# A two-layer transformer kernel: modulation sums on contiguous operands, and a new order of loads and products in the mixer

## The chip, the cores and the metric

One Trainium2 chip, of which the kernel uses one core. The metric is the device time of one execution in microseconds (us).

## What is computed

Two layers, each a token mixer and a mixture of experts, on 256 tokens of width 1024, in float32. Both halves of a layer begin with a modulated norm, whose shift, scale and gate come from a vector c and a matrix of 1024 x 3072:

```python
def adaln(c, w, b):
    m = jax.nn.silu(c) @ w + b
    shift, scale, gate = jnp.split(m, 3, axis=-1)
    return shift[:, None, :], scale[:, None, :], gate[:, None, :]

for l in range(DEPTH):
    shift, scale, gate = adaln(c, ada_mix_w[l], ada_mix_b[l])
    h = rmsnorm(x, norm_mix_g[l]) * (1.0 + scale) + shift
    x = x + gate * token_mixer(h, ...)
    shift, scale, gate = adaln(c, ada_ffn_w[l], ada_ffn_b[l])
    h = rmsnorm(x, norm_ffn_g[l]) * (1.0 + scale) + shift
    x = x + gate * channel_mixer(h, ...)
return rmsnorm(x, final_g)
```

The token mixer projects h by w_in to q, k, v of a dilated attention with 12 heads (ya), to u of a pooling mixer (yb), to the latents cq, ckv and a rotary part kr of a latent attention with 8 heads (yc), and to three gates. It returns (sigmoid(ga) * (ya @ w_oa) + sigmoid(gb) * (yb @ w_ob) + sigmoid(gc) * (yc @ w_oc)) @ w_out. The channel mixer routes each token to 8 of 64 experts and adds a shared one.

## The kernel before

The program is written by hand for each engine: what each of TensorE, VectorE, ScalarE, GpSimd and the load queue SyncE does is a list in order, and semaphores tie the lists together. A wait therefore holds up all that stands behind it on its engine. `hybrid_trunk` runs a prologue, then a loop over the two layers with `mixer_block` and `experts_block`, with a barrier after each block.

**Modulation sums.** silu(c) @ w has one row, so VectorE does it. The weight arrives in 16 pieces of 128 x 1536 (`ada_source`, L163: partition p holds the rows 8p to 8p + 7, piece n is half n % 2 of row k = n // 2), and `ada_step` (L167) adds silu_c[:, k] times the piece to `ada_acc` [128, 3072]. `sum_columns` (L802) then has TensorE add up the 128 partitions: a stationary operand of 128 columns and a moving one of a single column of ones, 8 for the shift and 8 for the scale, and `sum_gate` (L810) does the gate by four instructions of 512 columns. The columns of tile k are those 8m + k, so a stationary operand has its elements eight apart:

```python
mm = pe.matmul(bank[0][:, part * KD + k:part * KD + k + 1],
               ada_acc[:, part * D + k:(part + 1) * D:KD], ones[:, 0:1], start=True, stop=True)
```

The prologue makes the first sums (ada_mix of layer 0) with a ring of 8 slots, loaded by SyncE (L201 to L206). Each mixer makes two more: ada_ffn of its layer in steps 0 to 15, spread over the projections, and ada_mix of the next layer in steps 16 to 31, one per unit of attention, with a ring of 2 slots that ScalarE loads (`load_ada`, L525). A load waits for the step two back (`ada_used`), and ScalarE issues load n + 2 behind the n-th projection that it takes out of PSUM. `take_sums` (L634) turns the sums into mod_a, mod_b and the gate row. A float32 product appears in the trace as two instructions.

**The mixer.** The norm is taken (`norm_act`, `norm_dve`), x is normalised into `xn` (L338), turned by TensorE into banks 2 to 5 (`turn_pe`, L326), and ScalarE writes hT = mod_a * x + mod_b, eight tiles of 128 x 256 (`modulate_act`, L341). The semaphore hT_ready counts once, behind the last tile. Then come the projections (`project`, L822) through banks 0 and 1 in turn; `take_projection` (L544) takes each out on ScalarE, and projection n waits until n - 2 is taken. Weights go through a ring of two slots, `wring`, in the order of `W_LOADS` (L92): load n is issued when the last projection of load n - 2 is done. Load 0 is issued by ScalarE at the start of the block, the others by SyncE behind ten small loads of constants. The list `first` (L449) holds two projections of u, two of the latents, and from the narrow load (160 columns) the last latent tile and kr (32 columns); `second` holds q/k (6), v (3), the latent q (3), k (4) and v (2). Between them TensorE sums the squares of the latents over the partitions (L872), VectorE computes their norm (L675 to L689) and ScalarE one root (L568). VectorE meanwhile computes the pooling (L655 to L671) and the rotary part (L693 to L705).

Behind `second` TensorE does, in this order: the pool products (L883), the column and gate sums (L890), the turn of q and kr (L893), for which ScalarE copies five results out of banks 2 and 3, and then the 20 units of attention (L907). A unit is a pair of heads and a block of 128 queries: scores (L921), softmax on VectorE and ScalarE, turn of p (L933), p times v (L946), and in 11 of the units one of the 12 gate projections. Behind attention come the last gate projection (L950), the turn of y (L952 to L957) when VectorE has scaled and added the heads with coefficients whose exponentials ScalarE computes (L613 to L615), the four groups of branch products (L960 to L972, weights w_o = w_oa, w_ob, w_oc), the turn of their mix, and w_out (L983).

**The experts.** x is normalised and turned again, and the router's logits are 16 products on hT (L1672), behind the last tile of hT. They go to bank 7. ScalarE takes the sigmoid (L1299), VectorE chooses the experts, and TensorE runs half of the shared expert meanwhile (L1693). Then 64 experts and more items for crowded ones are streamed.

## Time and profile before

| | |
|---|---|
| Median of 3 runs | 1896.93 us (1895.9 to 1898.85) |
| Profiled execution: its own time | 1893.28 us |
| Profiled execution: span in the trace | 1891.5 us |
| Busy share of the span | TensorE products 92%, weight loads 54%, VectorE 37%, ScalarE 31%, GpSimd 5% |
| Prologue, up to the barrier | 0 to 43 us |
| Layer 0: mixer / experts | 43 to 400 / 401 to 960 us |

The span is what lies between the first and the last instruction of the trace; the execution's own time has some 2 us more around it. A row in order of time gives the start, the duration of the whole group, the engine, the line of the kernel, the operation, output <- inputs with partitions x elements, how many instructions the group has, and in brackets how long the engine was idle before it and what released it. PEld is TensorE's loading of a stationary operand. PEclk in a window is the clock that TensorE was granted: 1.00 is 2.4 GHz, 0.50 is 1.2 GHz. DVE is VectorE, ACT ScalarE, PE TensorE, SPq the queue of SyncE.

### The profile page before, as it was taken

What the parts mean: (1) busy time and instruction counts of PE and PEld (TensorE: products, weight loads), DVE (VectorE), ACT (ScalarE), POOL (GpSimd) and SP (SyncE); (2) the same over time, 40 slices, a digit from 0 to 9 for tenths busy, and PEclk for the clock granted to TensorE, in tenths of its full rate; (3) what the DMA queues carried; (4) which work ended last, traced back from release to release, by engine and by line L of the source; (5) the groups of instructions that cost most, each with busy time, mean ns of one, the idle gap of its engine ahead of it and who ended that gap; (6) DMA issues with size and microseconds to landing.
All of it is one profiled execution on the core that took longest, in us unless ns stands there. A gap on an engine that the chain in (4) does not pass through costs nothing. (4 is left out here: it accounts for less than half of the span.)

```text
span 1891.5 us, 31834 instructions
## 1 busy us (share of the span) xinstructions
PE 1745.6 (92%) x11272; PEld 1026.3 (54%) x11272; DVE 702.3 (37%) x1785; ACT 589.3 (31%) x1363; POOL 91.9 (5%) x187
## 2 busy tenths in 40 slices
PE   0999999979999999999969999998899999999995
PEld 0786555445555545555558755543555555455553
DVE  7342464233333333333326226531523333333333
ACT  1101322022444444444411032200234444444442
POOL 3000000000000000000000000000000000000000
PEclk9999999879999999999969999998799999999997
DMA  7675564245999978999946646531779999699994
GB/s 307 218 270 186 203 244 151 89 185 229 393 421 422 422 298 322 423 423 422 379 153 220 242 172 239 198 113 45 317 287 416 422 423 385 236 419 423 421 422 198
DMA packets 115164, 556.04 MB, mean 294 GB/s; under 512 B 13312, under 2 KB 18432, under 8 KB 65152
## 3 DMA queue, kind: packets, MB, share of 16 engines
q1 hardware_dynamic: 103776, 500.33, 66.0%
q10 hardware_dynamic: 11296, 54.53, 7.9%
q8 instruction: 52, 0.85, 0.2%
q14 instruction: 40, 0.33, 0.1%
HBM read 553.78 MB, written 1.05 MB: 293 GB/s over the span
## 5 line engine op out<-in xcount | busy, mean ns | idle before, releaser
L1582 PE MATMUL bank<-w,xg 128*64 128x512 f32 x1280 | 292.2, 598 | 0.0
L1598 PE MATMUL bank<-w,gT 128*64 128x512 f32 (+1 forms) x1536 | 216.6, 482 | 2.3 <-ACT gT L1267 1.3
L838 PE MATMUL bank<-wring,m_hT 128*128 128x512 f32 x448 | 197.9, 595 | 0.0
L1362 DVE TENSOR_REDUCE w_slot<-spread 128x1 f32<-128x4 f32 x136 | 21.4, 157 | 430.0 <-ACT spread L1265 430.0
L1242 ACT ACTIVATE stage<-bank,mod_b,mod_a 128x256 f32 (+1 forms) x284 | 144.6, 561 | 94.8 <-PE bank L1646 93.7
L832 PE MATMUL bank<-m_hT,wring 128*128 128x256 f32 x672 | 153.9, 393 | 13.6 <-ACT m_hT L346 8.2
L1582 PEld LDWEIGHTS bank<-w,xg 128*64 128x64 f32 x1280 | 85.0, 136 | 148.6 <-issue 137.6
L177 DVE SCALAR_TENSOR_TENSOR ada_acc<-ada_ring,silu_c,ada_acc 128x1536 f32<-128x1536 f32 x70 | 125.9, 1816 | 87.8 <-DMA ada_ring<-in_ada_ffn_w 86.3
L1265 ACT ACTIVATE spread<-bank 128x260 fp32r<-128x260 f32 x136 | 52.7, 387 | 336.6 <-PE bank L1629 336.6
L1646 PE MATMUL bank<-onehot,xn_hi 128*128 128x256 f32 x568 | 155.5, 307 | 1.7 <-DVE onehot L1373 1.7
L1646 PEld LDWEIGHTS bank<-onehot,xn_hi 128*128 128x128 f32 x568 | 107.0, 188 | 86.9 <-issue 84.7
L832 PEld LDWEIGHTS bank<-m_hT,wring 128*128 128x128 f32 x672 | 132.7, 198 | 35.3 <-ACT m_hT L346 9.0
L1646 PE MATMUL bank<-onehot,xn_lo 128*128 128x256 f32 x568 | 140.7, 281 | 0.0
L838 PEld LDWEIGHTS bank<-wring,m_hT 128*128 128x128 f32 x448 | 83.3, 190 | 98.5 <-issue 98.1
L1368 DVE SCALAR_TENSOR_TENSOR y_l<-bank,w_slot,y_h 128x512 fp32r<-128x512 f32 (+1 forms) x136 | 87.1, 641 | 91.9 <-ACT y_h L1274 87.4
L1204 POOL COPY xg<-stage 128x256 f32 (+3 forms) x136 | 71.7, 528 | 980.3 <-PE bank L1582 582.4
L1612 PE MATMUL bank<-y_h,spread 64*128 64x256 f32 (+1 forms) x1088 | 115.0, 314 | 2.2 <-DVE y_l L1368 2.2
L1587 PE MATMUL bank<-w,xg 128*32 128x256 f32 x1792 | 108.6, 382 | 0.0
L1340 DVE TENSOR_TENSOR up_sum<-bank,odd_half 64x512 f32<-64x512 f32 (+1 forms) x136 | 78.0, 573 | 82.4 <-ACT odd_half L1252 82.4
L1646 PEld LDWEIGHTS bank<-onehot,xn_lo 128*128 128x128 f32 x568 | 107.5, 189 | 0.1
L1598 PEld LDWEIGHTS bank<-w,gT 128*64 128x64 f32 (+1 forms) x1536 | 62.9, 121 | 79.2 <-issue 52.3
L1274 ACT ACTIVATE y_h<-bank,w_slot 128x512 fp32r<-128x512 f32 (+1 forms) x136 | 81.8, 601 | 65.8 <-PE bank L1598 64.4
(306 smaller groups left out, 2024.3 us busy)
## 6 DMA issues: line engine op xcount, KB each, us to landing
w<-in_exp_w SPq DMA_DIRECT2D x384, 1024.0 KB, 13.6
wring<-in_w_in SPq DMA_DIRECT2D x22, 2048.0 KB, 9.4
ada_ring<-in_ada_ffn_w ACTq DMA_DIRECT2D x32, 768.0 KB, 4.9
ada_ring<-in_ada_mix_w ACTq DMA_DIRECT2D x32, 768.0 KB, 4.0
ada_ring<-in_ada_mix_w SPq DMA_DIRECT2D x16, 768.0 KB, 7.5
wring<-in_w_out SPq DMA_DIRECT2D x4, 2048.0 KB, 8.0
w<-in_sh_w SPq DMA_DIRECT2D x6, 1024.0 KB, 8.5
wring<-in_w_in ACTq DMA_DIRECT2D x2, 2048.0 KB, 9.8
```

Of the source, the lines that this page charges most:

```text
L177: ins = dve.scalar_tensor_tensor(acc, ring[:, n % slots], silu_c[:, k:k + 1], acc, ALU.mult, ALU.add)
L832: mm = pe.matmul(ps[:, j * T:(j + 1) * T], w[:, k, col + P * j:col + P * (j + 1)], hT[:, k], start=(k == 0), stop=(k == KD - 1))
L838: mm = pe.matmul(ps[:, 0:width], hT[:, k, blk * P:(blk + 1) * P], w[:, k, col:col + width], start=(k == 0), stop=(k == KD - 1))
L1242: ins = act.activation(to[:, k], at[:, j * 256:(j + 1) * 256].rearrange("p (a s) -> p a s", a=1), ACT.Identity, bias=g["mod_b"][:, 1, k:k ...
L1274: act.activation(y_h[:, 0:cols], y_bank[:, 0:cols], ACT.Copy, scale=w_slot[:, i.parity:i.parity + 1]).then_inc(S["y_hi"], 1)
L1340: dve.tensor_tensor(up_sum[:, 0:cols], up_bank[i.parity][0:WIDE, 0:cols], odd_half[:, 0:cols], ALU.add).then_inc(S["added"], 1)
L1368: dve.scalar_tensor_tensor(y_l[:, 0:cols], y_bank[:, 0:cols], w_slot[:, i.parity:i.parity + 1], y_h[:, 0:cols].bitcast(F32), ALU.mult, ALU ...
L1582: mm = pe.matmul(up_bank[i.parity][odd * WIDE:(odd + 1) * WIDE, :], xg[:, i.parity, k], w13[:, i.slot, :, k], start=first, stop=last)
L1587: mm = pe.matmul(up_bank[i.parity][rows, 0:FF], xg[:, i.parity, k, 0:NARROW], w13[:, i.slot, m, k], start=first, stop=last)
L1598: mm = pe.matmul(y_bank[part * w:(part + 1) * w, 0:cols], gT[:, i.parity, j * w:(j + 1) * w], w2[:, i.slot, j, cols * part:cols * (part + ...
L1612: mm = pe.matmul(acc[q][:, blk * 256:(blk + 1) * 256], spread[rows, i.parity, blk, 0:P], y[rows, 256 * n:256 * (n + 1)], start=False, stop ...
L1646: mm = pe.matmul(to[:, 256 * j:256 * (j + 1)], xs[:, blk, k], onehot[:, blk], start=(blk == 0 and xs is xn_hi), stop=(blk == TB - 1 and xs ...
```

## The change

Seven edits:

1. `ada_step`: the shift and scale parts of `ada_acc` are kept in tiles of 128 adjacent columns, so that `sum_columns` has contiguous stationary operands. VectorE reads the weight piece eight elements apart instead, and a step becomes two instructions. `ada_used` counts twice per step.
2. The narrow load of w_in goes first, and its two projections with it.
3. hT_ready counts once per tile. The first projection of the mixer and the first half of the router's products wait for each tile as they come to it; the logits move to bank 3.
4. The first q/k projection goes ahead of the sums of the latents' squares, and ScalarE's root behind three of the projections of `second`.
5. q is turned ahead of the pool products and the modulation sums. VectorE does modulation steps 14 and 15 behind the rotary part. The waits for VectorE's gate and for the pool results move from the start of attention to its second unit.
6. The w_ob products of the first two branch groups go ahead of the turn of y, which uses banks 2, 3 and 5. ScalarE takes the last gate projection ahead of the exponentials of the coefficients.
7. VectorE's blocks of modulation steps are cut at 0, 4, 9, 14, 16 instead of 0, 2, 6, 16.

```diff
-W_LOADS = [("w_in", COL_U, 512), ("w_in", COL_C, 512), ("w_in", COL_C + 512, 160)]
+W_LOADS = [("w_in", COL_C + 512, 160), ("w_in", COL_U, 512), ("w_in", COL_C, 512)]
...
-            acc = ada_acc[:, 1536 * half:1536 * (half + 1)]
-            if k == 0:
-                ins = dve.tensor_scalar(acc, ring[:, n % slots], silu_c[:, 0:1], None, ALU.mult)
+            columns = [ada_acc[:, D * part:D * (part + 1)].rearrange("p (k m) -> p k m", k=KD) for part in range(2)]
+            w = ring[:, n % slots]
+            if half == 0:
+                pieces = ((columns[0], w[:, 0:D].rearrange("p (m k) -> p k m", k=KD)),
+                          (columns[1][:, :, 0:P // 2], w[:, D:1536].rearrange("p (m k) -> p k m", k=KD)))
             else:
-                dve.wait_ge(used, n - 1)
-                ins = dve.scalar_tensor_tensor(acc, ring[:, n % slots], silu_c[:, k:k + 1], acc,
-                                               ALU.mult, ALU.add)
-            ins.then_inc(used, 1)
+                pieces = ((columns[1][:, :, P // 2:P], w[:, 0:512].rearrange("p (m k) -> p k m", k=KD)),
+                          (ada_acc[:, 2 * D:3 * D], w[:, 512:1536]))
+            if k > 0:
+                dve.wait_ge(used, 2 * (n - 1))
+            for acc, part in pieces:
+                if k == 0:
+                    ins = dve.tensor_scalar(acc, part, silu_c[:, 0:1], None, ALU.mult)
+                else:
+                    ins = dve.scalar_tensor_tensor(acc, part, silu_c[:, k:k + 1], acc, ALU.mult, ALU.add)
+                ins.then_inc(used, 1)
...
-                mm = act.activation(hT[:, k], banks[k // 2][:, (k % 2) * T:(k % 2 + 1) * T], ACT.Identity,
-                                    bias=mod_b[:, which, k:k + 1], scale=mod_a[:, which, k:k + 1])
-            mm.then_inc(S["hT_ready"], 1)
+                act.activation(hT[:, k], banks[k // 2][:, (k % 2) * T:(k % 2 + 1) * T], ACT.Identity,
+                               bias=mod_b[:, which, k:k + 1], scale=mod_a[:, which, k:k + 1]).then_inc(S["hT_ready"], 1)
...
-                act.wait_ge(S["ada_used"], n - ADA_SLOTS + 1)
+                act.wait_ge(S["ada_used"], 2 * (n - ADA_SLOTS + 1))
...
+            if n == len(first) + 3:
+                act.wait_ge(S["rstd_sq"], 1)
+                act.activation(rstd[:, :, 0], rstd[:, :, 1], ACT.Sqrt).then_inc(S["rstd_sq"], 1)
...
+        take_projection(len(projections) - 1)
         for qb in range(TB):
             act.wait_ge(S["coef_in"], qb + 1)
             act.activation(fac[:, 2 * qb], fac[:, 2 * qb], ACT.Exp).then_inc(S["coef_out"], 1)
-        take_projection(len(projections) - 1)
...
-                                   ada_acc[:, part * D + k:(part + 1) * D:KD], ones[:, 0:1], start=True, stop=True)
+                                   ada_acc[:, part * D + k * P:part * D + (k + 1) * P], ones[:, 0:1], start=True, stop=True)
...
+                        if n == 0:
+                            pe.wait_ge(S["hT_ready"], k + 1)
...
-        pe.wait_ge(S["proj_taken"], 5)
+        project(len(first))
+        pe.wait_ge(S["proj_taken"], len(first))
...
         for u in range(len(UNITS) + 2):
+            if u == 1:
+
+                pe.wait_ge(S["ada_bcast"], 2)
+                pe.wait_ge(S["mixed_taken"], 2)
...
         project(len(projections) - 1)
+        branch(1, 1)
+        pe.wait_ge(S["proj_taken"], len(projections))
+        branch(0, 1)
         pe.wait_ge(S["y_ready"], TB)
...
+            for br in ((0, 2) if n < 2 else (0, 1, 2)):
+                mm = branch(n, br)
             mm.then_inc(S["branch_ready"], 1)
...
+                if blk == 0:
+                    pe.wait_ge(S["hT_ready"], k + 1)
+                mm = pe.matmul(logits[:, blk * NE:(blk + 1) * NE], hT[:, k, blk * P:(blk + 1) * P], router_w[:, k],
```

The new `branch(n, br)` holds the products of branch br in group n, as in the loop before: w_oa has two, w_ob and w_oc four products of 512 columns each, into bank 3 * (n % 2) + br.

## Rows read from the trace of the kernel before

**Rows 1.** The page: busy time of each engine, share of the span, instructions.

```profile
PE 1745.6 (92%) x11272; PEld 1026.3 (54%) x11272; DVE 702.3 (37%) x1785; ACT 589.3 (31%) x1363; POOL 91.9 (5%) x187
```

**Rows 2.** Waits of TensorE: releaser, us in total, times, longest us.

```profile
PE bank L832 <- ACT m_hT L346: 8.2, 2, 4.2
...
PE bank L832 <- DMA wring<-in_w_in: 5.4, 2, 2.9
PE bank L955 <- DVE q_y L775: 5.1, 2, 2.5
```

**Rows 3.** In order of time, VectorE before layer 0: start us, us, instruction.

```profile
16.38 24.64 DVE L177 SCALAR_TENSOR_TENSOR ada_acc<-ada_ring,silu_c,ada_acc 128x1536 f32<-128x1536 f32 x14
```

**Rows 4.** One line's instructions: duration ns min/median/max, first and last start us, forms.

```profile
L174 DVE TENSOR_SCALAR ada_acc<-ada_ring,silu_c x10: 1009/1014/1393, 5.9 to 1134.4; 128x1536 f32<-128x1536 f32 x10
...
L338 DVE TENSOR_SCALAR xn_o<-x,small x4: 1134/1150/1154, 48.9 to 970.4; 128x1024 f32<-128x1024 f32 x4
...
L806 PEld LDWEIGHTS bank<-ones,ada_acc x128: 312/335/336, 43.3 to 1117.1; 128*128 128x128 f32 x128
...
L844 PEld LDWEIGHTS bank<-wring,m_hT x128: 190/190/338, 93.4 to 1088.6; 128*128 128x128 f32 x128
```

**Rows 5.** In order of time, front of layer 0's mixer, VectorE and ScalarE.

```profile
54.52 0.17 DVE L638 TENSOR_TENSOR mod_b<-bank,cols 128x8 f32<-128x8 f32 x1 [3.39 <-DMA cols<-in_ada_ffn_b]
...
55.91 2.85 ACT L346 ACTIVATE m_hT<-bank,mod_b,mod_a 128x256 f32<-128x256 f32 x6
...
112.53 0.60 ACT L550 ACTIVATE qk_t<-bank 128x512 f32<-128x512 f32 x1 [6.54 <-PE bank L832]
```

**Rows 6.** In order of time, the same stretch, TensorE.

```profile
58.81 15.94 PE L832 MATMUL bank<-m_hT,wring 128*128 128x256 f32 x64 [3.95 <-ACT m_hT L346]
...
76.31 17.43 PE L832 MATMUL bank<-m_hT,wring 128*128 128x256 f32 x80
93.58 3.98 PE L844 MATMUL bank<-wring,m_hT 128*128 128x32 f32 x32
...
103.72 16.54 PE L832 MATMUL bank<-m_hT,wring 128*128 128x256 f32 x68 [2.58 <-DMA wring<-in_w_in]
```

**Rows 7.** Windows: us, busy (instructions) per engine, PEclk, DMA share, GB/s.

```profile
97.40:100.20 2.80, 2.80 (x8) 2.26 (x9) 0.00 (x0) 0.22 (x1) 0.00 (x0) 0.51 1.00 394
...
199.30:202.30 3.00, 2.56 (x19) 1.72 (x17) 1.29 (x2) 2.13 (x4) 0.00 (x0) 1.00 0.00 0
```

**Rows 8.** The page: a DMA issue, KB each, median us from issue to landing.

```profile
wring<-in_w_in SPq DMA_DIRECT2D x22, 2048.0 KB, 9.4
```

**Rows 9.** In order of time, from the last projection to attention, TensorE, then VectorE.

```profile
186.71 1.89 PE L885 MATMUL bank<-att,pool_w_sb 128*128 128x256 f32 x8
188.43 7.56 PE L806 MATMUL bank<-ones,ada_acc 128*128 128x1 f32 x32
195.85 3.60 PE L813 MATMUL bank<-ada_acc,ones 128*128 128x512 f32 x4
...
204.27 0.93 PE L921 MATMUL bank<-qk_t 64*128 64x128 f32 x8 [1.96 <-ACT kT_mixT L586]
...
199.49 1.29 DVE L646 TENSOR_TENSOR gate_ffn<-bank,gate_ffn 128x512 f32<-128x512 f32 x2 [3.02 <-PE bank L813]
```

**Rows 10.** In order of time, the router's products, TensorE.

```profile
414.06 7.09 PE L1674 MATMUL bank<-router_w_sb,stage 128*128 128x64 f32 x32 [2.01 <-ACT stage L346]
```

**Rows 11.** In order of time, two units of attention: ScalarE's exponentials, TensorE's turn.

```profile
279.41 0.39 ACT L599 ACTIVATE att<-att,neg_max 128x128 f32<-128x128 f32 x1
...
282.63 0.38 PE L933 MATMUL bank<-ident,att 128*128 128x128 f32 x2
```

**Rows 12.** In order of time, end of attention and turn of y, ScalarE, then TensorE.

```profile
315.69 0.21 ACT L615 ACTIVATE fac<-fac 128x12 f32<-128x12 f32 x1 [0.64 <-DVEq L754]
320.66 0.60 ACT L558 ACTIVATE tanh_g<-bank 128x512 f32<-128x512 f32 x1 [4.76 <-PE bank L838]
...
323.15 1.53 PE L955 MATMUL bank<-ident,q_y 128*128 128x128 f32 x12 [2.52 <-DVE q_y L775]
```

More of the change, by code:

```diff
@@ L79 @@
 ADA0_SLOTS = 8
+ADA_BEFORE_ROPE = 14
 RING = 4
@@ L587, in _ @@
             ins.then_inc(S["qt_taken"], 1)
+        for i in range(2):
+            act.wait_ge(S["mixed_ready"], i + 1)
+            for j in range(2):
+                ins = act.activation(ybT[:, 2 * i + j], bank[6 + i][:, j * T:(j + 1) * T], ACT.Copy,
+                                     scale=pscale[:, 2 * i + j:2 * i + j + 1])
+            ins.then_inc(S["mixed_taken"], 1)
         for n in range(2 * KD, 2 * KD + ADA_SLOTS):
@@ L876, in _ @@
         mm.then_inc(S["sums_ready"], 1)
-        for n in range(len(first), len(first) + len(second)):
+        for n in range(len(first) + 1, len(first) + len(second)):
             if projections[n][0] == "Q":
@@ L880, in _ @@
             project(n)
-        pe.wait_ge(S["pooled_ready"], 1)
-        pe.wait_ge(S["ada_bcast"], 1)
-        for i in range(2):
-            for j in range(2):
-                mm = pe.matmul(bank[6 + i][:, j * T:(j + 1) * T], pool_w[:, 2 * i + j], pooled[:, 2 * i + j],
-                               start=True, stop=True)
-            mm.then_inc(S["mixed_ready"], 1)
-        pe.wait_ge(S["ada_used"], 2 * KD)
-        pe.wait_ge(S["proj_taken"], len(first) + len(second))
-        sum_columns()
-        sum_gate(1)
         pe.wait_ge(S["rope_ready"], 1)
@@ L901, in _ @@
             mm.then_inc(S["qt_ready"], 1)
+        pe.wait_ge(S["pooled_ready"], 1)
+        pe.wait_ge(S["ada_bcast"], 1)
+        for i in range(2):
+            for j in range(2):
+                mm = pe.matmul(bank[6 + i][:, j * T:(j + 1) * T], pool_w[:, 2 * i + j], pooled[:, 2 * i + j],
+                               start=True, stop=True)
+            mm.then_inc(S["mixed_ready"], 1)
+        pe.wait_ge(S["ada_used"], 4 * KD)
+        pe.wait_ge(S["proj_taken"], len(first) + len(second))
+        sum_columns()
+        sum_gate(1)
         pe.wait_ge(S["qt_taken"], 5)
-        pe.wait_ge(S["mixed_taken"], 2)
-        pe.wait_ge(S["ada_bcast"], 2)
         gate_n = len(first) + len(second)
-        pe.wait_ge(S["proj_taken"], gate_n)
         for u in range(len(UNITS) + 2):
+            if u == 1:
+                pe.wait_ge(S["ada_bcast"], 2)
+                pe.wait_ge(S["mixed_taken"], 2)
             if u < len(UNITS):
@@ L948, in _, with branch @@
                 mm.then_inc(S["o_ready"], 1)
+        def branch(n, br):
+            half, blk = n // TB, n % TB
+            load = W_AT["w_o", 512 * half]
+            pe.wait_ge(w_loaded[load % W_SLOTS], W_LANDED[load])
+            w = w_view(load, 10, 512)
+            src, at = ((yT, 0), (ybT, 0), (yT, 2))[br]
+            _, row, rows = W_BRANCH_ROWS[br]
+            for j in range(rows):
+                mm = pe.matmul(bank[3 * (n % 2) + br][:], src[:, at + j, blk * P:(blk + 1) * P],
+                               w[:, row + j], start=(j == 0), stop=(j == rows - 1))
+            return mm
         project(len(projections) - 1)
+        branch(1, 1)
+        pe.wait_ge(S["proj_taken"], len(projections))
+        branch(0, 1)
         pe.wait_ge(S["y_ready"], TB)
@@ L954, in _ @@
                 for blk in range(TB):
[L955 removed]
+                    mm = pe.transpose(bank[yt_bank[i]][:, j * T + blk * P:j * T + (blk + 1) * P],
                                       y_nat[:, blk, (2 * i + j) * P:(2 * i + j + 1) * P], ident[:])
             mm.then_inc(S["yt_ready"], 1)
[L958 removed]
         pe.wait_ge(S["yt_taken"], 3)
         for n in range(2 * TB):
[L961 removed]
             if n >= 2:
                 pe.wait_ge(S["branch_taken"], n - 1)
[L964 to L971 removed]
+            for br in ((0, 2) if n < 2 else (0, 1, 2)):
+                mm = branch(n, br)
             mm.then_inc(S["branch_ready"], 1)
@@ L1000, in experts_block @@
     up_bank, y_bank, gather_bank = bank[4:6], bank[6], bank[7]
+    logits = bank[3]
     xn_hi = sb("xn_hi", [P, TB, KD, P], F32R)
```

50 lines of the change are left out of this document (14 added, 36 removed).

## The prediction

> **What bounds the kernel now.** I read the waits of TensorE first, then its order of time, then the clock. TensorE is the engine to watch: it is busy for 92% of the span [rows 1], and its waits are few and short [rows 2]. Those rows stand at the seams of the mixer, each wait twice, once per layer; the layers repeat each other, so I work in layer 0 and double. The expert stage has no wait for weights in the list of waits, so what a seam gives back should reach the end. One stretch is not bound by TensorE: before layer 0 VectorE runs fourteen modulation steps without a gap, 24.64 us, and everything waits for their end [rows 3].
>
> **Prologue, VectorE.** A step was one instruction on 1536 elements. The spacing is (24.64 - 1.81) / 13 = 1.756 us. It becomes two instructions, and of the 3072 elements of a pair of steps 2048 are now read eight elements apart (1536 in the even step, 512 in the odd one). The trace has no two-input instruction with such an operand. Bound from below: the stride is free, and only a second fixed cost comes on top. With the contiguous rate at 1.07 ns an element (1.81 us [rows 4] less 0.17 fixed, the length of a short instruction [rows 5], over 1536), that is 1.756 - 1.643 = 0.11 us a step, 14 x 0.11 = 1.5 us. Nearest rows for the stride: a one-input instruction reading x in this pattern takes 1.15 us for 1024 elements, while the contiguous one takes 1.014 us for 1536 [rows 4]. Less 0.17 us fixed each, that is 0.957 against 0.549 ns, a factor of 1.74. TensorE agrees: a weight load with this stride takes 335 ns, a contiguous one 190 ns, a factor of 1.76 [rows 4]. So 1.07 x 1.75 = 1.9 ns. Even step: 1536 x 1.9 + 0.22 = 3.14 us; odd step: 512 x 1.9 + 1024 x 1.07 + 0.22 = 2.29. The pair costs 5.43 instead of 3.51, seven pairs **+13.4 us**. I take this, since two engines give the same factor. The two steps that only multiply stay behind a transfer.
>
> The Trainium skill (Vector Engine (DVE) Microarchitecture Reference, "Measured stream behaviour on trn2") gives 1.73 ns per column with one source hopping at every element, against 1.054 contiguous; as an estimate by that page the prologue would grow by about 10.9 us and the total come out 2.5 us lower. This case's rows show the factor in neighbours only.
>
> **Front of the mixer.** The first product starts at 58.81, 3.95 us after the turn of x, because all eight tiles of hT are waited for. The modulation constants were released by a small load at 54.52, the tiles come from 55.0 on, and the last six take 2.85 us [rows 5, 6]. Now the first projection takes tile k as it comes, one per 0.475 us. Its start lies between 54.9 (the constants land earlier behind a load of 640 KB instead of 2 MB) and 55.6 (they don't). I take 55.2: **-3.6**. TensorE at half clock needs 0.86 us a tile, so the tiles don't hold it up.
>
> Work up to the end of the first q/k projection, at full clock: 256-wide products at 17.43 / 80 = 0.215 us. 16 for the narrow latent tile, 128 for u and the other latents, 32 for q/k: 37.8; kr 4.0; the gate sum 1.7; the latent sums 10 x 0.215 = 2.2; in all 45.7. Before, 58.81 + 45.7 = 104.5, and q/k is taken at 112.53 [rows 5, 6]. The other 8 us are: half clock at the start (64 products in 15.94 instead of 13.8) 2.1; half clock after kr, whose 32-column products let it fall (0.51 over 97.4 to 100.2 [rows 7]), 1.8; the wait for the q/k weights 2.58; half clock again after it 1.6. The narrow load now goes first, so the slot of the q/k weights comes free two wide latent projections ahead of need instead of one narrow one: 2 x 6.9 = 13.8 us against 9.4 us from issue to landing of such a load [rows 8]. The q/k projection covers the wait of the sums for their squares. The last two items go: **-4.2**. The first two stay, since kr's narrow products only move. Front: **-7.8** a layer.
>
> What the moves queue up: ScalarE waits after each take for the modulation step two loads back. With steps of 3.1 and 2.3 us, load 2 holds it for some 2 us after the gate sum, and loads 4 and 6 for 3 us or less, ending about 3 us before the next take is due. Nothing on TensorE.
>
> **Seam to attention.** Before: pool mix from 186.71, the 32 column sums in 7.56, four gate products in 3.60 at half clock, q turned in 3.0, 1.96 us for ScalarE's last copy, scores at 204.27 [rows 9]. Contiguous and at full clock a column sum should take what kr's do, 3.98 / 32 = 0.124 us [rows 6]; at half clock I bound it by the router's 7.09 / 32 = 0.22 [rows 10]. New order from 186.71: turns 3.0; pool mix 1.9; sums 4.0, or 4.4 with the clock falling near their end, as it did behind kr; gate 3.6; in all 199.6. ScalarE's copies of q, which came 5.0 us after the turn began, end at 191.7 and hold nobody. Late next is VectorE: it adds the two gate halves before TensorE may write bank 4, 0.2 + 1.3 us [rows 9], of which unit 0's scores cover 0.4. Unit 1's scores start at 201.1 instead of 204.7: **-3.7** (-5.5 if the clock doesn't fall).
>
> Rope ahead of the last two steps costs nothing: they end well before the sums. In attention two steps now take 1.9 us more of VectorE per 10.2 us. There the second unit's exponentials end at 279.8 and TensorE takes them at 282.63 [rows 11], so 2.8 us are free: nothing.
>
> **Turn of y.** TensorE waited 2.52 us for y [rows 12]. It now does two w_ob products of eight instructions each, 16 x 0.43 = 6.9 us, that it did later. But ScalarE takes the last gate first, and that take ran at 320.66 to 321.26; the two exponentials of the coefficients, done at 315.90, move behind it, to about 321.7. From their end to y VectorE needs 323.15 - 315.9 = 7.2 us, so y comes at 328.9 and TensorE, free at 327.5, still waits 1.4. It turns y 5.8 us later and has 6.9 us less to do: **-1.0**. The take leaves TensorE no wait.
>
> **Router.** It waited 2.01 us for tile 8 of hT, then ran 32 products in 7.09 [rows 10]. The first 16 now run from the end of the turn, each as its tile comes, and end 0.4 after the last tile; the rest take 3.5. **-3.1** a layer, half clock before and after. The choice of experts starts from the same logits and moves along.
>
> **Sum.** 2 x (7.8 + 3.7 + 1.0 + 3.1) = 31.2 less 13.4 = 17.8 us. The profiled execution took 1893.28, its span 1891.5; the changed one should take 1875.5. The median of the runs is 1896.93, 3.65 higher, so the forecast is **1879**.
>
> **Rivals.**
> - The stride is free on VectorE. For: the one-input row runs at 0.96 ns, below the two-input contiguous 1.07, so one stream may keep its pace. Against: two rows with one factor. Prologue +1.5: 1867. Chance 0.13.
> - The clock falls already in the turn of q. For: now turn, pool mix and sums follow each other, 9 us with little wide work, and column sums brought it down before. Against: it read 1.00 through the same turn [rows 7]. Pool mix +1.9, sums 7.0 instead of 4.4: 4.5 a layer, 1888. Chance 0.12. The Trainium skill (TensorE: Matmul & The Clock Gate, "PE-mode transpose") says that transposes don't count as busy for the clock; by that rule this is the case to expect, and the row disagrees so far.
> - The q/k weights are late again or the first products wait for w_u: 4 us a layer lost, 1887. Chance 0.07.
> - Slower: VectorE's strided rate r is far higher. A pair costs 2.048 r + 1.54. Above r = 2.4 the 2.8 us in attention are used up and TensorE waits in eight pairs a layer; gain and loss meet at 7 (2.048 r - 2.0) + 8 x 2 (2.048 r - 4.8) = 31, r = 2.6. At r = 2.8 it is 26 + 15 = 41 lost: 1907. The rows say 1.9. Chance 0.05.
>
> **Numbers.** My forecast's own range, 1871 to 1886, has 0.60 (with 0.03 for effects that cancel to nothing). A measurement of this kernel tells 0.2% from nothing, 3.8 us. Faster by more: 0.90; within: 0.04; slower: 0.06. The range for 8 in 10 goes from the free stride with the clock staying up (1867 - 3.6) to the clock rival: 1864 to 1889.
>
> **What would show it.** Prologue: VectorE's fourteen steps end 13 us later than 41.0, with spacings of 3.1 and 2.3. Front: first product within 0.7 us of the end of the turn, no wait for w_in before q/k. Column sums at 0.12 us spacing; a wait for VectorE of about 1 us before unit 1. About 1.4 us still waiting for y. Router begins at the end of its turn. If the prologue grows by under 5 or over 20 us, my stride price is wrong; if TensorE waits for exponentials in attention, the slower rival is right.

## The result, and the profile after

The median went from 1896.41 us (4 runs, 1894.96 to 1898.85) to **1862.59 us** (4 runs, 1859.44 to 1864.14): ratio 0.9818, 95% interval 0.9801 to 0.9836, 33.8 us less where 17.8 were forecast. The same kernel timed again beside the last experiments gave 1865.85 us (5 runs, 1861.51 to 1866.64) and 0.9841 (0.982 to 0.9863). Both lie clearly below the forecast of 1879, and the first below the range's low end of 1864. The profiled executions took 1893.28 and 1864.14 us, 29.1 less; the other 4.7 us are how each profiled execution stands to its median (3.1 below before, 1.6 above after). The forecast had put the median of the changed kernel 3.65 us above its profiled execution; it lies 1.6 below, which is 5.2 us of the 16.4 by which the forecast missed.

To place the difference I read the starts of the same groups of TensorE in both traces. Each stretch runs from the start of the first group that is named to the start of the next (in layer 1 the last one runs to the end of TensorE's last product); the first stretch of a layer starts at its column sums. Us, layer 0 / layer 1:

| stretch | before | after | change | forecast |
|---|---|---|---|---|
| start of the program to first column sum | 43.29 | 56.65 | +13.4 | +13.4 |
| to the products on the latents (front, q/k, v) | 124.92 / 127.11 | 114.55 / 115.20 | -10.4 / -11.9 | -7.8 each |
| pool mix or turn of q to first gate projection (seam) | 18.42 / 18.47 | 13.80 / 14.87 | -4.6 / -3.6 | -3.7 each |
| to the turn of mix (attention, y, branches) | 158.63 / 158.63 | 157.41 / 158.89 | -1.2 / +0.3 | -1.0 each |
| to the turn of x in the expert stage | 44.62 / 44.64 | 43.43 / 43.70 | -1.2 / -0.9 | 0 |
| to the tables (router, shared expert) | 29.95 / 29.95 | 26.79 / 26.88 | -3.2 / -3.1 | -3.1 each |
| to the end of the layer | 524.28 / 513.41 | 522.98 / 512.00 | -1.3 / -1.4 | 0 |

The stretch between latents and seam, 18.5 us, did not change. The column of changes adds up to -29.1.

The page of the kernel after, busy time. TensorE has 25.7 us less busy time for the same 11272 instructions, VectorE 68.9 us more [rows 1]:

```profile
PE 1719.9 (92%) x11272; PEld 1004.2 (54%) x11272; DVE 771.2 (41%) x1865; ACT 586.8 (32%) x1363; POOL 90.5 (5%) x187
```

Waits of TensorE after (releaser: us in total, times, longest us). The waits for hT and for w_in [rows 2] are gone, that for y is half of what it was, and three lines are new or longer: the choice of experts (L1475), the normalised x ahead of the mixer's turn (L347, 1.3 us in all before) and VectorE's gate before unit 1 (L654).

```profile
PE bank L1716 <- DVEq L1475: 4.5, 2, 2.3
...
PE bank L339 <- DVE xn_o L347: 2.9, 2, 2.0
PE bank L981 <- DVE q_y L783: 2.6, 2, 1.3
...
PE bank L932 <- DVE gate_ffn L654: 1.6, 2, 1.0
```

Prologue after, VectorE in order of time. The first line is the two steps that only multiply, the second the fourteen others, as 28 instructions: 36.72 us against 24.64 [rows 3].

```profile
6.43 4.21 DVE L185 TENSOR_SCALAR ada_acc<-ada_ring,silu_c 128x1024 f32<-128x1024 f32 x4 [3.27 <-DMA ada_ring<-in_ada_mix_w]
...
17.66 36.72 DVE L187 SCALAR_TENSOR_TENSOR ada_acc<-ada_ring,silu_c,ada_acc 128x1024 f32<-128x1024 f32 x28
```

Front of layer 0 after, TensorE in order of time, to be laid beside [rows 6]. No projection waits; the first 16 records take 3.64 us, and the 160 behind the gate sum run on into the latent sums (L884) and q/k without a gap. The gate sum (L821) runs at half clock here, 3.55 us; in layer 1 it took 1.96, but there the first 16 records took 4.93.

```profile
64.55 3.65 PE L339 MATMUL bank<-ident,xn_o 128*128 128x128 f32 x16 [0.95 <-DVE xn_o L347]
68.02 3.64 PE L841 MATMUL bank<-m_hT,wring 128*128 128x256 f32 x16
71.50 3.78 PE L853 MATMUL bank<-wring,m_hT 128*128 128x32 f32 x32
75.09 3.55 PE L821 MATMUL bank<-ada_acc,ones 128*128 128x512 f32 x4
78.47 34.70 PE L841 MATMUL bank<-m_hT,wring 128*128 128x256 f32 x160
113.01 2.32 PE L884 MATMUL bank<-kT_mixT,ones 128*128 128x256 f32 x10
```

The start of layer 1's front, the kernel before, then the kernel after:

```profile
979.46 16.42 PE L832 MATMUL bank<-m_hT,wring 128*128 128x256 f32 x64 [4.24 <-ACT m_hT L346]
```

```profile
966.53 4.93 PE L841 MATMUL bank<-m_hT,wring 128*128 128x256 f32 x16
```

Seam after, against [rows 9]: sums 0.116 us apart, gate sum at half clock, and 0.96 us for VectorE before unit 1.

```profile
189.70 1.04 PE L898 MATMUL bank<-ident,q_y 128*96 128x128 f32 x8
...
194.35 3.71 PE L814 MATMUL bank<-ones,ada_acc 128*128 128x1 f32 x32
197.92 3.57 PE L821 MATMUL bank<-ada_acc,ones 128*128 128x512 f32 x4
...
202.87 0.70 PE L932 MATMUL bank<-qk_t 64*128 64x256 f32 x4 [0.96 <-DVE gate_ffn L654]
```

Turn of y, and router to shared expert, after ([rows 12] and [rows 10]). 1.31 us of waiting for y are left. The router's 32 products take 4.44 us, but the choice of experts is now waited for (2.27 us), and the second product of the shared expert takes 8.73 us, where it took 7.03 before.

```profile
327.18 1.53 PE L981 MATMUL bank<-ident,q_y 128*128 128x128 f32 x12 [1.31 <-DVE q_y L783]
...
404.34 3.67 PE L339 MATMUL bank<-ident,stage 128*128 128x128 f32 x16 [9.95 <-DVE stage L347]
407.81 4.44 PE L1694 MATMUL bank<-router_w_sb,stage 128*128 128x64 f32 x32
412.09 7.09 PE L1701 MATMUL bank<-w,stage 128*128 128x512 f32 x16
421.44 0.45 PE L1716 MATMUL bank<-chosen,ones 128*64 128x64 f32 x4 [2.27 <-DVEq L1475]
...
422.47 8.73 PE L1701 MATMUL bank<-w,stage 128*128 128x512 f32 x16
```

### The profile page after: what moved, and what is told of

Its sections match the earlier page's. It is cut to its first block and busy times, and to the rows that moved or that the text cites. A ratio compares the mean times of both kernels' runs of the same rounds, so it can differ in the third digit from the quotient of the medians.

```text
span 1862.3 us, 31914 instructions
## 1 busy us (share of the span) xinstructions
PE 1719.9 (92%) x11272; PEld 1004.2 (54%) x11272; DVE 771.2 (41%) x1865; ACT 586.8 (32%) x1363; POOL 90.5 (5%) x187
## 5 line engine op out<-in xcount | busy, mean ns | idle before, releaser
L187 DVE SCALAR_TENSOR_TENSOR ada_acc<-ada_ring,silu_c,ada_acc 128x1024 f32<-128x1024 f32 (+1 forms) x140 | 188.9, 1404 | 46.6 <-DMA ada_ring<-in_ada_ffn_w 44.7
L841 PE MATMUL bank<-m_hT,wring 128*128 128x256 f32 x672 | 147.4, 381 | 0.0
L841 PEld LDWEIGHTS bank<-m_hT,wring 128*128 128x128 f32 x672 | 128.8, 192 | 18.9 <-issue 1.3
```

What stands on the lines that cost most here:

```text
L187: ins = dve.scalar_tensor_tensor(acc, part, silu_c[:, k:k + 1], acc, ALU.mult, ALU.add)
L841: mm = pe.matmul(ps[:, j * T:(j + 1) * T], w[:, k, col + P * j:col + P * (j + 1)], hT[:, k], start=(k == 0), stop=(k == KD - 1))
```

## The experiments

Sixteen runs, one of them the changed kernel again, in four groups that each shared one chip and their runs of the kernel before. A ratio is to the kernel before, with its 95% interval. The changed kernel's own median was 1862.59 us in one group and 1865.85 in another, so a difference of 3 us between variants of it is not told by the medians; there the stretches of the traces carry the reading. "Records" counts TensorE's rows: a float32 product leaves two. No run takes back edit 4 or the w_ob products of edit 6 by themselves.

### Which edit brought the front

**mixer_all**: the changed kernel, one wait for all tiles.

```diff
-                        if n == 0:
-                            pe.wait_ge(S["hT_ready"], k + 1)
         g["turn_pe"](pe, xn, bank[2:6])
+        pe.wait_ge(S["hT_ready"], KD)
```

> The changed kernel (1862.6 us), but its first projection of the mixer waits for all eight tiles of hT again. Theory (the wait itself lets TensorE's clock fall, and that was half of the gain of the front): the first product comes 3 us later, and the 16 products of the first projection take over 5 us instead of 3.64 in layer 0, at half clock, with more of it behind the kr products; 5 to 6 us a layer, so 1873 to 1875. Rival (the gain was the earlier start alone, the clock's share is chance): 3 us a layer, 1869, first projection still 3.6.

Measured 1864.56 us, 0.9834 (0.9819 to 0.9849), within the spread of the changed kernel's own runs; barrier to latents 114.45 and 114.93 us, no longer than after. Both theories fell. TensorE in order of time:

```profile
69.56 3.72 PE L840 MATMUL bank<-m_hT,wring 128*128 128x256 f32 x16 [1.35 <-ACT m_hT L355]
73.11 3.65 PE L852 MATMUL bank<-wring,m_hT 128*128 128x32 f32 x32
```

Waiting for all eight tiles costs 1.35 us, not 3: with the constants there, ScalarE makes the first tiles while x is still being turned. The first product comes 1.6 and 1.0 us later after the barrier than in the changed kernel (12.93 and 13.45 us instead of 11.37 and 12.42), and the work behind it gives that back: the gate sum took 1.96 us instead of 3.55 in layer 0, the first 16 records 3.72 instead of 4.93 in layer 1. Taking hT tile by tile shortens the mixer's front by nothing in the changed kernel.

**mixer_warm**: mixer_all with products over the wait.

```diff
+        for _ in range(7):
+            pe.matmul(bank[1][:], ones[:, 0:P], x[:, 0, 0:512], start=True, stop=True)
         pe.wait_ge(S["hT_ready"], KD)
```

> As mixer_all, with seven 512-wide products behind the turn of x that nothing reads, about 3 us, so that TensorE works through the wait. Theory (the wait lets the clock fall): first projection and kr at full clock as in the changed kernel, only the later start is left, 3 us a layer: 1869, that is 4 to 6 below mixer_all. Rival (clock is chance): same time as mixer_all within 1 us.

Measured 1872.66 us, 0.9878 (0.9863 to 0.9892). I had mis-sized it: the seven products took 7.06 us, not 3, and the front grew by 5.1 and 5.8 us. As the wait was only 1.35 us and the clock full anyway, it tells nothing on the question.

**loads_undone**: the old order of the loads and of the first six projections in the changed kernel (edit 2 taken back; edit 4 and VectorE's new cuts stay).

```diff
-W_LOADS = [("w_in", COL_C + 512, 160), ("w_in", COL_U, 512), ("w_in", COL_C, 512)]
+W_LOADS = [("w_in", COL_U, 512), ("w_in", COL_C, 512), ("w_in", COL_C + 512, 160)]
-            dve.wait_ge(S["proj_taken"], grp // 2 + 3)
+            dve.wait_ge(S["proj_taken"], grp // 2 + 1)
...
```

> The changed kernel with the old order of loads and of the first six projections: the wide u load is first again. Theory (in the changed kernel the constants and the q/k weights come in time only through this order; hT tile by tile does not bring it): constants late again by 2.5 us or more, first product 0.5 to 1 us later than in the changed kernel because the tiles are taken as they come, then the wait of 2.6 us for the q/k weights and 1.6 to 3 us of half clock behind it: 5 to 7 us a layer, 1873 to 1876. Rival (the order does little, the tiles did it): no more than 2 us a layer, 1866.

Measured 1876.24 us, 0.9899 (0.9878 to 0.9921). Theory held, and the front lost more than it said: barrier to latents 122.87 and 124.07 us, 8.3 and 8.9 longer than after, where 5 to 7 were expected. TensorE in order of time:

```profile
69.10 15.88 PE L841 MATMUL bank<-m_hT,wring 128*128 128x256 f32 x64 [0.86 <-ACT m_hT L355]
...
111.72 9.85 PE L841 MATMUL bank<-m_hT,wring 128*128 128x256 f32 x32 [3.92 <-DMA wring<-in_w_in]
```

Here the tiles do bring an earlier start (0.86 us of waiting instead of 3.95), but the q/k weights are then waited for 3.92 us instead of 2.58, and the 32 records behind that wait take 9.85.

**before_loads**: the other way round, the order of loads and projections in the kernel before: edit 2, and also edit 4 (the first q/k projection ahead of the latent sums, ScalarE's root later), with VectorE's steps moved as far as the order needs (0 to 4, 4 to 9, then the rest).

```diff
-W_LOADS = [("w_in", COL_U, 512), ("w_in", COL_C, 512), ("w_in", COL_C + 512, 160)]
+W_LOADS = [("w_in", COL_C + 512, 160), ("w_in", COL_U, 512), ("w_in", COL_C, 512)]
-        ada_steps(0, 2)
+        ada_steps(0, 4)
...
-        pe.wait_ge(S["proj_taken"], 5)
+        project(len(first))
+        pe.wait_ge(S["proj_taken"], len(first))
...
```

> The kernel before with the order of the weight loads and of the first six projections of the changed kernel, and nothing else of it: all eight tiles of hT are waited for, q late, old layout of the modulation, old turn of y and router. Theory (the gain of the front comes from the load order, since it brings constants and q/k weights in time): from the barrier to the products on the latents 114 to 116 us instead of 124.9 and 127.1, the wait behind the turn of x down from 4 to about 1.4 us, no wait for w_in, front 9 to 12 us a layer: 1874 to 1877. Rival (half of the front's gain needs the tiles taken one by one): 118 to 120 us, 1883.

Measured 1875.33 us, 0.9889 (0.9867 to 0.991): edits 2 and 4 with the new cuts are worth 20 us. Barrier to latents 114.47 and 115.01 us, the whole gain of the front; by loads_undone 8.3 and 8.9 us of the 10.4 and 11.9 hang on edit 2, and the rest is not split between edit 4 and the others. Some of the gain was lost again: first gate projection to turn of mix took 5 us a layer more than before, with a granted clock of 0.94 and 0.92 in windows where it had been 1.00. Why it was lower there is not shown.

```profile
56.14 3.72 PE L831 MATMUL bank<-m_hT,wring 128*128 128x256 f32 x16 [1.49 <-ACT m_hT L346]
...
64.98 34.70 PE L831 MATMUL bank<-m_hT,wring 128*128 128x256 f32 x160
99.52 2.32 PE L874 MATMUL bank<-kT_mixT,ones 128*128 128x256 f32 x10
```

### The clock at front and router

**before_warm**: the kernel before, TensorE busy through its wait for hT.

```diff
         g["turn_pe"](pe, xn, bank[2:6])
+        for _ in range(4):
+            pe.matmul(bank[1][:], ones[:, 0:P], x[:, 0, 0:512], start=True, stop=True)
```

> The kernel before, with four 512-wide products behind the turn of x that nothing reads (about 3.9 us at full clock), so that TensorE works through its 4 us wait for hT. Nothing starts earlier. Theory (an idle wait of 4 us at this place costs TensorE its full clock): the 64 records behind it take 13.8 us instead of 15.9 and 16.4, 2.1 + 2.6 = 4.7 us in the two layers: 1891.5 (ratio 0.9975). Rival (the clock fell for another reason, the turn or the column sums ahead of it): the products take 16 us as before, 1896 or a little more.

Measured 1888.58 us, 0.9976 (0.9962 to 0.999; the two medians alone, 1888.58 and 1895.04, lie further apart).

```profile
58.84 14.08 PE L834 MATMUL bank<-m_hT,wring 128*128 128x256 f32 x64 [0.73 <-ACT m_hT L346]
...
103.49 6.67 PE L834 MATMUL bank<-m_hT,wring 128*128 128x256 f32 x17 [4.17 <-DMA wring<-in_w_in]
```

First product where it was (58.84), the 64 records in 14.08 us instead of 15.94 [rows 6] (layer 1: 13.98 instead of 16.42): theory held for the products. For the time it did not. The q/k weights still come at 103.5, and the wait for them grows from 2.58 to 4.17 us, in layer 1 from 2.85 to 5.09. Barrier to latents is 126.05 and 125.98 us, in sum the 252.03 of the kernel before: the transfer takes the clock's gain back. The execution is shorter all the same, and that lies in stretches that this edit doesn't touch: turn of mix to turn of x took 41.92 and 41.82 us instead of 44.62 and 44.64. So half-clock work ahead of a late transfer cost nothing here; that it would cost once the transfer is in time follows, but no run isolates it.

**router_all** and **router_warm**: the changed kernel, the router waiting for all tiles, without and with the two lines of products below.

```diff
-                if blk == 0:
-                    pe.wait_ge(S["hT_ready"], k + 1)
         g["turn_pe"](pe, xn, bank[4:8])
+        for _ in range(2):
+            pe.matmul(bank[2][:], ones[:, 0:P], x[:, 0, 0:512], start=True, stop=True)
+        pe.wait_ge(S["hT_ready"], KD)
```

> The changed kernel, but the router waits for all eight tiles of hT. Theory (wait lets the clock fall): wait of 2 us, then the 32 products take about 7 us instead of 4.44, 4.8 us later at the shared expert; up to 1.7 us of it comes back as a shorter wait for the choice of experts, so 6 to 9 us in two layers, 1869 to 1871. Rival (earlier start alone): the products take 4.4 us after the wait, 2 us a layer, 1866 or less.

> As router_all (the changed kernel, router waiting for all tiles of hT, 1868.7 us), with two 512-wide products behind the turn that nothing reads, so that TensorE works through the 2 us of waiting. Theory (the idle wait makes the router's products run at half clock): the 32 products take 4.4 us instead of 7.09, the shared expert starts 9.8 us after the turn's start instead of 12.55; up to 1.7 us comes back later; 1864 to 1867. Rival (narrow products alone bring the clock down): 7.1 us and 1868.7 as before.

Measured 1868.69 us, 0.9856 (0.9842 to 0.987), and 1866.95 us, 0.985 (0.9828 to 0.9872). TensorE in order of time, router_all, then router_warm:

```profile
410.98 7.09 PE L1693 MATMUL bank<-router_w_sb,stage 128*128 128x64 f32 x32 [2.00 <-ACT stage L355]
417.86 8.65 PE L1700 MATMUL bank<-w,stage 128*128 128x512 f32 x16
```

```profile
409.80 2.77 PE L1690 MATMUL bank<-x,ones 128*128 128x512 f32 x4
412.41 3.68 PE L1695 MATMUL bank<-router_w_sb,stage 128*128 128x64 f32 x32
```

In the traces theory held: behind the wait of 2 us the products cost double, and with the same wait filled they run at full clock. The medians don't part the two, as their intervals overlap. From the turn of x to the tables it is 29.9 us with the wait, 28.5 and 28.3 with it filled, 26.8 after.

The rows of the clock say how (windows: us, busy time and instructions of TensorE, its weight loads, VectorE, ScalarE, GpSimd, granted clock, share and rate of the DMAs). The kernel before, router; then the kernel after:

```profile
417.00:421.00 4.00, 4.00 (x21) 4.00 (x20) 0.00 (x0) 0.00 (x0) 0.00 (x0) 0.50 1.01 424
421.00:423.00 2.00, 2.00 (x4) 0.97 (x4) 1.36 (x17) 1.56 (x2) 0.00 (x0) 0.50 1.02 426
423.00:425.00 2.00, 2.00 (x4) 0.74 (x4) 1.73 (x10) 0.00 (x0) 0.00 (x0) 0.64 0.99 414
```

```profile
404.40:408.00 3.60, 3.60 (x18) 3.60 (x18) 2.59 (x5) 3.60 (x6) 0.00 (x0) 0.50 1.02 428
...
409.00:410.00 1.00, 1.00 (x9) 1.00 (x8) 0.93 (x10) 0.98 (x4) 0.00 (x0) 0.81 1.05 442
410.00:411.00 1.00, 1.00 (x12) 1.00 (x10) 0.05 (x4) 1.00 (x1) 0.00 (x0) 1.00 1.03 434
```

The clock is at 0.50 (1.2 GHz) already when the turn of x begins, behind 10 us in which TensorE waits for the norm. With work right behind the turn it is back within the router's products; with a 2 us hole it is back only in the shared expert, at 424. Here the short wait does not bring the clock down. It keeps it down (coef_first, below, is late without such a wait).

### The parts of the seam and of the turn of y

**q_late**: the changed kernel, q turned behind the sums.

```diff
         sum_gate(1)
+        pe.wait_ge(S["rope_ready"], 1)
+        for i in range(5):
...
```

> The changed kernel with q turned behind the sums again (ScalarE's copies in that order too). Expected by the sum of the prediction: the wait of 2 us for ScalarE's last copy of q comes back, that of 1 us for VectorE's gate before unit 1 goes: seam 13.8 becomes 14.8 to 15.8 in layer 0, 1865 to 1866.5. Rival (the order of the turn is worth nothing, the seam's gain is the faster column sums alone): 1862.6 within 1.

Measured 1866.24 us, 0.9853 (0.9831 to 0.9876), with the median within the spread of the changed kernel's runs. Seam 16.52 and 16.14 us instead of 13.80 and 14.87, more than the 14.8 to 15.8 expected; the old wait is back:

```profile
204.65 1.62 PE L932 MATMUL bank<-qk_t 64*128 64x128 f32 x8 [1.98 <-ACT kT_mixT L594]
```

**sums_undone** (old layout for both sets of modulation) and **mixed_sums** (old layout for the mixer's set, whose steps run in the prologue and in attention and whose sums lie beside the norm of x; new layout for the expert stage's, whose sums lie at the seam).

```diff
-        def ada_step(dve, ring, n, loaded, used):
+        def ada_step(dve, ring, n, loaded, used, whole, done):
+            if whole:
+                acc = ada_acc[:, 1536 * half:1536 * (half + 1)]
...
-                g["ada_step"](dve, ada_ring, n, ada_loaded, S["ada_used"])
+                g["ada_step"](dve, ada_ring, n, ada_loaded, S["ada_used"], n >= 2 * KD, n - 1 + 2 * KD)
-        sum_columns()
+        sum_columns(True)
```

> The changed kernel with the modulation layout undone for both sets: VectorE contiguous, all column sums strided. Prologue 13.4 us shorter, the 32 sums at the seam 7.5 us instead of 3.7 to 4.1: 3.7 us a layer. By the sum 1862.6 - 13.4 + 7.4 = 1856.6, between the changed kernel and mixed_sums (1851.5), which says that the new layout pays at the seam and costs in the prologue. Rival (the strided sums are hidden or cost only their half): 1851 to 1853, no slower than mixed_sums.

> The changed kernel with the old layout (one contiguous instruction of VectorE per step, stride in the column sums) for the modulation of the mixer, whose steps run in the prologue and in attention, and the new layout for that of the expert stage. Theory (strided rate 1.9 ns an element, all of it paid in the prologue): prologue 13.4 us shorter; the column sums of the mixer are strided again but lie beside the norm of x; 1849, faster than both kernels. Rival (the column sums at the mixer's start delay the turn of x or the clock): 1852 to 1856.

Measured 1859.04 us, 0.9809 (0.9787 to 0.9831), and **1851.45 us**, 0.9764 (0.9752 to 0.9777). In both the first column sum starts at 43.2, 13.45 us sooner than after. The sums at the seam, sums_undone, then mixed_sums:

```profile
181.61 7.56 PE L806 MATMUL bank<-ones,ada_acc 128*128 128x1 f32 x32
```

```profile
180.20 4.12 PE L825 MATMUL bank<-ones,ada_acc 128*128 128x1 f32 x32
```

Both are 2.4 us above their sums (1856.6 and 1849). With all sums strided the seam takes 17.82 and 18.36 us. The new layout is worth 3.5 to 4 us at each seam and costs 13.4 us once in the prologue: undone for both sets the kernel is no slower than the changed one. Kept where it pays, it beats both kernels, by 11 us and more.

**coef_first**: the two exponentials ahead of the last take. **mixed_coef**: this and mixed_sums together.

```diff
-        take_projection(len(projections) - 1)
         for qb in range(TB):
             act.wait_ge(S["coef_in"], qb + 1)
...
+        take_projection(len(projections) - 1)
```

> The changed kernel with ScalarE's two exponentials of the branch coefficients ahead of its take of the last gate projection, as in the kernel before. Theory (the prediction's: y is late because these exponentials wait for that take): the wait for y before its turn, 1.31 us, goes or falls to 0.2, nothing else waits: 1.1 to 1.3 us a layer, 1860. Rival (TensorE now waits for the take of the gate instead, ahead of the second of the products put in front): same time within 0.5.

> mixed_sums (1851.5 us) and coef_first together, the best version so far if both hold: 1851.5 less 2.2 to 2.6 = 1849, ratio to the kernel before 0.976.

Measured 1865.55 us, 0.9834 (0.9812 to 0.9857), and 1851.37 us, 0.976 (0.9739 to 0.9782): no gain of the medians in either (the five runs of coef_first spread from 1859.70 to 1866.94 us, and the profiled one is the fastest). The place itself did as expected: the wait for y is gone and the stretch to the turn of mix fell from 157.41 to 155.87. But then 7 us of router products at half clock follow, with no wait ahead of them:

```profile
323.96 1.47 PE L981 MATMUL bank<-ident,q_y 128*128 128x128 f32 x12
...
405.73 6.93 PE L1694 MATMUL bank<-router_w_sb,stage 128*128 128x64 f32 x32
```

w_out and the way to the turn of x took 44.6 us instead of 43.4, and turn to tables 27.6 instead of 26.8 (layer 1: 44.3 instead of 43.7, 27.6 instead of 26.9). So the gain of 1.5 us in layer 0 was followed by 2.0 us lost in these two stretches, in the second with the clock at 0.50; that the gain caused the loss is not shown.

### The wait for the norm

What stayed open was whether that 10 us wait is the cause. **mixed_fill** has six products in it, **mixed_coef_fill** the same on mixed_coef, **mixed_fill2** five more at the end of the expert stage; **after_again** is the changed kernel.

```diff
         pe.nop().then_inc(S["scatter_done"], 1)
+        for _ in range(6):
+            pe.matmul(bank[4][:], ones[:, 0:P], g["ada_acc"][:, 0:512], start=True, stop=True)
         pe.wait_ge(S["norm_ready"], TB)
```

> mixed_sums (1851.5 us) with six 512-wide products that nothing reads, at the start of the expert stage's code of TensorE, in its 10 us wait for the norm. Theory (the low clock in the turn of x and the router comes from that wait): clock 1.00 in the turn, turn about 2 us instead of 3.67, router products 3.7 instead of 4.5, the second product of the shared expert at full clock (7.03 instead of 8.73): 2.5 to 4 us a layer, 1843 to 1847. Rival (the clock does not depend on that wait, or the products delay the turn): 1851 or more.

> mixed_coef (1851.4 us) with the same six products. Theory (what coef_first gains at the turn of y, 1.5 us a layer, was given back behind the wait for the norm through the clock): router products 3.7 instead of 6.9, and now below mixed_fill by about 2 to 3 us, 1841 to 1845. Rival (the 1.5 us are lost elsewhere): equal to mixed_fill within 1.

> mixed_fill with five more such products at the end of the expert stage, where TensorE waits 10.9 us for the next layer. Only layer 1's front can gain: column sums 3.7 to 5 us instead of 7, turn and first products at a higher clock, but the turn of x still waits for the norm, so 1 to 2.5 us: 1842 to 1846. Rival (5 us of idle time that remain at the layer's end bring the clock down again): same as mixed_fill.

> The changed kernel again, beside the others on one chip: 1862.6 within 1.5, ratio 0.982 within 0.002.

Measured 1848.55 us, 0.9751 (0.9729 to 0.9773); **1844.61 us**, 0.9728 (0.9707 to 0.9749); 1850.23 us, 0.9757 (0.9734 to 0.9779); 1865.85 us as told above, outside the 1.5 us that I had given it. mixed_fill and mixed_fill2 missed the times that I expected of them too (1843 to 1847 and 1842 to 1846). mixed_fill, TensorE in order of time and two windows:

```profile
385.03 5.39 PE L1700 MATMUL bank<-ada_acc,ones 128*128 128x512 f32 x12 [3.27 <-PEq L372]
391.72 1.97 PE L349 MATMUL bank<-ident,stage 128*128 128x128 f32 x16 [1.29 <-DVE stage L357]
394.30 7.20 PE L1708 MATMUL bank<-router_w_sb,stage 128*128 128x64 f32 x32 [0.62 <-ACT stage L365]
```

```profile
394.00:397.00 3.00, 2.60 (x13) 1.84 (x13) 2.86 (x18) 3.00 (x8) 0.00 (x0) 1.00 1.01 429
397.00:400.00 3.00, 3.00 (x14) 2.89 (x15) 0.42 (x5) 1.63 (x2) 0.00 (x0) 0.52 1.01 426
```

The first half of the theory holds: with the wait filled, the turn of x takes 1.97 us instead of 3.67, at 1.00. The second does not. The clock now falls inside the router's 64-column products, which take 7.2 us. Turn to tables is 26.95 and 26.34 us in mixed_fill, 26.88 and 25.20 in mixed_sums, so what it gained over mixed_sums lies in other stretches, and I don't put its 2.9 us down to the fill. mixed_coef_fill is the fastest version, 3.9 us below mixed_fill, where the 1.5 us a layer at the turn of y would give 3.1; turn to tables is 27.0 us, 27.6 in mixed_coef. Its time came as expected and its reason did not: the router's products took 7.21 us, not 3.7. mixed_fill2 gained nothing: its products took 7.17 us in layer 0, 5.24 us of waiting remained behind them, and layer 1's column sums took 7.77 us instead of the 3.7 to 5 expected. That is its rival's forecast.

## Why the prediction was wrong in size, step by step

- **Prologue, +13.4: right to 0.1, by two errors that cancel.** The fourteen steps grew by 12.1 us, not 13.4. A strided 1024-element instruction takes 2.04 us; less 0.17 fixed that is 1.83 ns an element, where I took 1.9. The rest, 1.3 us, is mostly the two multiply-only steps, which I had wrongly left at nothing: they end at 10.6 us instead of 9.6, and the fourteen start at 17.66 instead of 16.38. The Trainium skill (Vector Engine (DVE) Microarchitecture Reference, "Measured stream behaviour on trn2") has 1.73 ns for one source that hops 4 KiB at every element, where this one steps 32 bytes; the 1.83 ns of the row lies between it and my 1.9.
- **Front, -7.8 a layer: this is the step that failed; -10.4 and -11.9 measured.** "The first two stay", the prediction said of the half clock at the start (2.1 us) and behind kr (1.8), with a reason for the second only. Half of it or less stayed. Before, the 64 records at the start took 2.0 and 2.4 us more than in before_warm at full clock, and the latent sums 3.78 and 4.09 us where they now take 2.32. After, layer 0 has no loss at the start (3.64 us for 16 records) and 1.7 us in the gate sum (3.55 instead of 1.88); layer 1 has 1.3 us at the start (4.93) and none behind kr (1.96). So some 1.8 and 2.8 us went that the sum had kept. For the start, before_warm ties the half clock to the 4 us wait for hT: with the wait filled, the products ran at full clock in both layers. Behind kr the cause stays open: mixer_all and before_loads show no half clock there at all. Most of the rest is the start itself (-3.6 forecast): barrier to first product went from 15.52 to 11.37 in layer 0 and from 16.85 to 12.42 in layer 1, -4.15 and -4.43. It was laid to the wrong edit in the main: in mixer_all, which waits for all tiles, 2.6 and 3.4 us of it are there through the constants in time, and what the tiles add was given back behind. The weight wait went, as forecast, and TensorE did not lose its clock in it.
- **Seam, -3.7: right.** -4.6 and -3.6. Column sums 3.71 and 4.07 (forecast 4.0 to 4.4), gate sum at half clock as forecast, 0.96 us for VectorE. q_late and sums_undone confirm both parts in the length of the seam. Attention got no wait for its steps.
- **Turn of y, -1.0: right at its place,** 1.31 us of waiting left (1.4 forecast). Over the whole stretch it shows in layer 0 only (-1.2); in layer 1 (+0.3) the clock read 0.54 in the first 3 us of it.
- **Router, -3.1: right over the stretch, wrong inside it.** "Half clock before and after" was not so: products 4.44 us, shared expert 4.8 us sooner. Then 1.7 us net were given back: the shared expert's first product was 1.7 us shorter, the wait for the choice of experts 1.7 longer, and the second product, now at half clock, 1.7 longer. The forecast met this net by luck.
- **Not in the sum at all: -2.1 (w_out) and -2.7 us (experts),** stretches that the change hardly touches, and that the sum put at nothing. I put them down to the clock, whose mean over the execution rose from 0.959 to 0.970. Which level such a stretch gets is not this change's doing alone. In two executions of the changed kernel itself the stretch from w_out to the turn of x in layer 1 took 39.64 and 37.69 us, and before_warm, with the code of the kernel before in these places, was 2.7 and 2.8 us shorter there. So how much of these 4.8 us belongs to the change stays open, and so does what makes the router's products in coef_first run at half clock.

The terms of the miss, in the profiled executions: front 6.7, w_out and experts 4.8, seam 0.8, turn of y -1.0, in all 11.3 us of 29.1; the medians add the 5.2 us told above. The rival "the clock falls in the turn of q" was wrong (in layer 1 it read 1.00 through turn and pool mix, 0.88 in the sums and 0.50 only from the gate sum on). The rival of a free stride was wrong too. I had also given the measurement too little room: nine runs of the changed kernel spread over 7.2 us.

## What to carry to other kernels

When a wait of an engine goes, price what follows it as well: here 2 us of waiting kept 32 products at half clock. It is no rule: 1.35 us of waiting in mixer_all left the clock full. And ask first whether a later wait for a transfer takes that gain back, as in before_warm. And a layout that trades one engine's rate for another's is to be chosen per use: the same edit paid 4 us at the seam, where TensorE was waited for, and cost 13 us in the prologue, where VectorE was.

## What I had not expected of the hardware

- The clock was low before the short waits, not because of them, in the router and in layer 1's front. It was at 0.50 in the turn of x behind a 10 us wait. After, it was back at 410 in the router, whose turn began at 404.3, and at 970 in layer 1's front (turn at 963.1). Before, with a hole behind the turn, it was back at 425 (turn at 408.4) and 985 (971.5). coef_first, without a hole, was as late: turn at 402.3, clock 0.50 until 414 and 1.00 only from 416. And mixer_all, with a hole of 1.64 us in layer 1, stood at 1.00 from the first product on (968.3). So the hole is not all of it.
- The clock can fall again while the engine works without a gap: in mixed_fill it fell from 1.00 to 0.50 within the 64-column products, 0.62 us of waiting and the transposes ahead of them. In router_warm, with two wide products ahead instead, they ran at 1.00 throughout. In mixed_fill the 16 transposes just before ran at 1.00; the Trainium skill (TensorE: Matmul & The Clock Gate, "PE-mode transpose") says that transposes don't count as busy the same way, and no run here separates them from the products behind.
- In layer 0 the rows of the clock read 1.00 from the first product on, but the durations are those of layer 1 at 0.50: sums 7.74 and 7.77 us, turn 3.67 and 3.67, the first 64 records 15.94 and 16.42. I take it that the record begins only at the first change, which is not shown; the durations decide.
